# Where GpSimd's queue asks for the early gathered rows: three weight splits further forward

**Profiler page.** How to read it: one execution, slowest core, us unless ns; L and a number is a source line. 1 busy time by engine, 2 the same in 40 slices (tenths; PEclk the granted TensorE clock), 3 DMA queues, 4 the chain that set the end, 5 groups by cost and what they waited for, 6 DMA issues and landing times.

```text
span 2622.9 us, 29598 instructions
## 1 busy us (share of the span) xinstructions
PE 2339.0 (89%) x11005; PEld 1786.3 (68%) x11005; DVE 1487.4 (57%) x2697; ACT 667.5 (25%) x1421; POOL 927.9 (35%) x552
## 2 busy tenths in 40 slices
PE   6799999899789999999977777777789999999996
PEld 6699977655468879999977777777734444344442
DVE  2376654444632334999985656665445555555555
ACT  2244420123322312333433333333200000000001
POOL 8454554400014244266644444444311111111110
PEclk9799999855799999999988888888899999999998
DMA  6323233200133121366547677777899999999995
GB/s 233 107 97 109 94 127 113 89 16 16 48 94 137 49 95 64 107 230 177 171 125 289 244 267 272 271 279 262 301 357 367 360 358 360 340 362 355 353 365 207
DMA packets 192546, 541.94 MB, mean 207 GB/s; under 512 B 17057, under 2 KB 116194, under 8 KB 158882
## 3 DMA queue, kind: packets, MB, share of 16 engines
q1 hardware_dynamic: 113024, 243.30, 28.1%
q0 software_dynamic: 27776, 201.40, 20.1%
q10 hardware_dynamic: 51618, 95.52, 10.0%
HBM read 472.18 MB, written 67.67 MB: 206 GB/s over the span
## 4 chain that ended last, share of the span: by engine, by line
PE 44%; DVE 23%; DMA 22%; issue 5%; ACT 3%; POOL 3%; ACTq 1%; SPq 0%; DVEq 0%; POOLq 0%
DMA ring<-uv,place_of 20%; PE ps L578 16%; PE ps L951 7%; PE ps L903 5%; PE ps L695 4%; PE ps L927 3%; PE ps L728 3%; DVE yg L1890 2%; PE ps L557 2%; PE ps L778 2%; POOL uL L496 1%; PE ps L732 1%; DVE chosen L1965 1%; POOL wL L490 1%; DVE pickf L1964 1%
## 5 line engine op out<-in xcount | busy, mean ns | idle before, releaser
L951 PE MATMUL ps<-vraw,gf 128*128 128x512 f32 x1536 | 675.7, 601 | 42.1 <-DVE gf L2052 31.1
L951 PEld LDWEIGHTS ps<-vraw,gf 128*128 128x128 f32 x1536 | 292.7, 192 | 424.7 <-issue 367.3
L1882 DVE SCALAR_TENSOR_TENSOR ring<-ring,xn 128x1024 f32<-128x1024 f32 x192 | 249.1, 1298 | 498.1 <-DMA ring<-uv,place_of 498.0
L496 POOL TENSOR_TENSOR uL<-uraw,uH 128x1024 fp32r<-128x1024 f32 x128 | 328.6, 2571 | 344.0 <-ACT uH L1391 343.7
L504 POOL DMA_INDIRECT ring<-uv,place_of x192 | 195.4, 1018 | 657.2 <-DVE yg L1890 573.2
L903 PE MATMUL ps<-actH,uH 128*128 128x384 f32 x1024 | 351.4, 343 | 2.7 <-POOL uL L496 2.0
L486 POOL TENSOR_SCALAR wH<-raw 128x1024 fp32r<-128x1024 f32 x112 | 120.9, 1099 | 646.1 <-PE ps L578 493.3
L903 PE MATMUL ps<-actL,uH 128*128 128x384 f32 x1024 | 345.7, 338 | 0.0
L903 PE MATMUL ps<-actH,uL 128*128 128x384 f32 x1024 | 345.1, 337 | 0.0
L578 PE MATMUL ps<-actH,wH 128*128 128x288 f32 (+1 forms) x960 | 287.1, 299 | 7.0 <-DVE actL L1552 7.0
L578 PE MATMUL ps<-actH,wL 128*128 128x288 f32 (+1 forms) x960 | 285.1, 297 | 0.0
(11 more groups left out here) (290 smaller groups left out, 3311.4 us busy)
## 6 DMA issues: line engine op xcount, KB each, us to landing
uraw<-wu SPq DMA_DIRECT2D x128, 512.0 KB, 4.0
vraw<-wv SPq DMA_DIRECT2D x128, 512.0 KB, 6.9
raw<-wts SPq DMA_DIRECT2D x56, 1024.0 KB, 4.9
ge_scratch<-ge ACTq DMA_DIRECT2D x128, 192.0 KB, 4.2
c_scratch<-cst ACTq DMA_DIRECT2D x12, 2048.0 KB, 9.2
cg<-c_scratch SPq DMA_DIRECT2D x32, 768.0 KB, 9.8
ge<-ge_scratch SPq DMA_DIRECT2D x128, 192.0 KB, 7.2
xres<-x ACTq DMA_DIRECT2D x2, 2048.0 KB, 12.1
```

Of the source, the lines that this page charges most:

```text
L496: pool.tensor_tensor(uL[:, u].rearrange("p k n -> p (k n)"), uraw[:, u, :], uH[:, u].rearrange("p k n -> p (k n)").bitcast(F32), ALU.subtr ...
L951: mm = pe.matmul(bank(2 * i + half), gf[:, q % GF_RING, i * P:(i + 1) * P], vraw[:, q % V_RING, half * CHUNK:(half + 1) * CHUNK], start=q ...
L1882: ve.scalar_tensor_tensor(row, row, 1.0, xn[:, x_at, :], ALU.mult, ALU.mult, accum_out=dots[:, s:s + 1])\
```

**Old kernel.**

- median of 3 runs: 2619.72 us (2613.31 to 2626.7)
- the profiled execution's own time: 2624.7 us
- its span, first to last instruction: 2622.9 us
- PE busy over the span: 2339.0 us (89%), mean granted clock 0.92
- DVE busy over the span: 1487.4 us (57%)
- POOL busy over the span: 927.9 us (35%)
- DMA over the span: 541.94 MB, mean 207 GB/s

**Reference program.**

```
q  = xn @ w_pq                         # 8 heads, two halves each
t1, i1 = top_k(q_first  @ keys1, 16);  t2, i2 = top_k(q_second @ keys2, 16)
ts, ci = top_k(t1[:,None] + t2[None,:], 16)      # 16 of the 256 pairs
e  = i1[ci // 16] * 128 + i2[ci % 16]            # expert numbers, of 16384
g  = softmax(ts)
act = gelu(sum_d xn[t,d] * u_tab[e][d])
out = sum_k (g * act) * v_tab[e]                 # 8 heads x 16 experts for a token
y   = rmsnorm(x + out)
```

**Change tried.** One number in POOL's program. The condition asks whether split n has reached the block of a group, plus a margin; the margin goes from 4 to 1:

```
@@ -527,7 +527,7 @@
             if n == GATES_AT:
                 pool.wait_ge(gates_ready, 1)
                 two_halves(gates_of, chosen[:, DENSE, 2, :])
-            while RING <= issued < EARLY_STEPS and hot_place(hot_of_step(issued - LAG)) // 2 + 4 <= n:
+            while RING <= issued < EARLY_STEPS and hot_place(hot_of_step(issued - LAG)) // 2 + 1 <= n:
                 gather(issued)
                 issued += 1
```

**Forecast.** The gate stretch was taken as bound by the path split, gather, landing, dot, `hot`, PE, high part. Terms 377 + 16 + 25 made 418 us instead of 521.8, 104 less: 2516 us from 2619.7, range 2482 to 2585 (8 in 10).

**After the run.** Run time went down by 3.3%.

The changed kernel takes 2534.25 us (median of 4 runs, 2527.56 to 2535.91) against 2621.14 for the kernel before (4 runs). The ratio is 0.9666, with a 95% interval from 0.9635 to 0.9697: some 87 us less, where 104 had been forecast. A second set of runs of the same kernel gave 2534.2 and a ratio of 0.9647 (0.9612 to 0.9682).

A forecast was written before the change was run, and what follows sets the result against it.

The forecast's parts named there:

- The stretch and its bound: Only the up stage's stretch with gates is slack, PE busy 426 of 541 us; the down stage stays at 707.
- When the gather goes out: In POOL's queue, gathers are issued once their buffer is free: 0 to 9.2 us gained each, nothing for 11 of 60.
- The path of the ring: Loop of sum, gather, landing, dot and `hot`: table ready at T + 23.2, PE wants it at T + 24.06.
- The splits behind the waiting gather: POOL holds back later splits until the gather is out; PE stands 0.7 to 1.0 us each, up to 16 us.
- rival D: POOL held at gathers starves PE of low parts if landings exceed 13.9 us: 15 us slower, 2635; chance 0.07.
- The 2 MB stores: In the up stage, each of 11 or 12 gate-table stores makes one gather land late: 25 us in all.
- DVE and POOL side by side: Dots beside splits slow down, 1.5 us each if so; nothing at least, by the skill's rule stage 418 to 430.
- The sum: For the stage with gates: 377 + 16 + 25 = 418 us instead of 521.8, 104 us less.
- The floor by bytes: The stretch with gates moves 134.83 MB, at 352 to 363 GB/s taking 371 to 383 us.
- A: Rival: the stage reaches its floors, landings stay 8.2, stores fall into gaps: 377 to 385 us, 2475 to 2483; chance 0.12.
- B: Rival: gathered rows come in a crowd, all landings 12.3 us: stage 470 us, total 2568; chance 0.17.
- C: Rival: the sum, not the place in POOL's queue, holds the gathers, so nothing moves: 2620; chance 0.04.

The follow-up runs named there:

- Margins 2 and 3: The changed kernel with 2 or 3 instead of 1 as the number at L530, which places early gathers among the splits: 2527.6 us and 2536.7 us.
- Margin 5: The kernel before with 5 instead of 4 at L530, early gathers one split further back: 2780.4 us, ratio 1.0601.
- Margin 0: The changed kernel with 0 instead of 1 at L530, early gathers one split further forward: 2627.3 us, ratio 1.0002.

**Why the prediction was right, and what it missed.**

*The stretch and its bound.* Right. All of the gain is in the stretch with the gates; the down stage takes the same time.

*When the gather goes out.* Right: every gather now waits for its sum, and follows it as soon as that is done. Margins 2 and 3 show the edge on one side: with 3 only 41 gathers still wait for their sum, and that is early enough. Margin 5 shows the slope beyond.

*The path of the ring.* It gave a table ready 0.9 us ahead of PE at a landing of 8.2. The median landing in the stage is even 6.8 us, where it was 8.1 in the stage before:

```profile
uraw<-wu SPq DMA_DIRECT2D x67, 512.0 KB, 5.9
c_scratch<-cst ACTq DMA_DIRECT2D x11, 2048.0 KB, 11.4
...
ring<-uv,place_of POOLq DMA_INDIRECT x61, 6.8
```

Why it fell stays open. It isn't only that each gather now goes out behind its own sum, for with the wait between the splits, where the stage is shorter still, the median is 7.8 us again.

*The splits behind the waiting gather.* The mechanism is right and stands as a wait of its own. It was put at up to 16 us, evenly, 0.7 to 1.0 each; it is 22.3 in 9 waits. The longest is no even hold but a late landing passed on: POOL waited 8.11 us at a gather for a sum whose dot had waited 6.63 us for rows, and PE then 6.96 for the split behind:

```profile
1681.51 1.22 DVE L1882 SCALAR_TENSOR_TENSOR ring<-ring,xn 128x1024 f32<-128x1024 f32 x1 [6.63 <-DMA ring<-uv,place_of]
...
1684.22 0.94 POOL L504 DMA_INDIRECT ring<-uv,place_of  x1 [8.11 <-DVE ps L1890]
1685.17 4.67 POOL L496 TENSOR_TENSOR uL<-uraw,uH 128x1024 fp32r<-128x1024 f32 x2
...
1687.38 3.56 DVE L1882 SCALAR_TENSOR_TENSOR ring<-ring,xn 128x1024 f32<-128x1024 f32 x1
...
1687.68 0.66 PE L903 MATMUL ps<-actH,uH 128*128 128x384 f32 x1 [6.96 <-POOL uL L496]
```

This is rival D's mechanism at single places. As a whole it did not come, since the median landing stayed far below the 13.9 us at which it would have decided. Margin 0 shows PE starved of low parts as D says, but by another hold: there the sum waits for ACT's coefficient (137.6 us), not behind a dot that waits for rows (15.4 us).

*The 2 MB stores.* Put at 25 us; without seven eighths of them the stage is 21 to 24.5 us shorter. The size came out, but in part by luck, for the loss comes by more ways than the one gather per store that was counted. The loads of `uraw` too become late (30.6 us of ACT's waits, none before), which the prediction held to be covered; PE's wait for `uL` falls from 22.3 to 7.1 us with the small stores; and 4 to 7 us are the dot at the end.

*DVE and POOL side by side.* This is the cost that was wrongly put at nothing. The prediction let it cost nothing beyond its sum and took `hot` to cover the split: "The lower bound of that cost is nothing, since `hot` covers the split in the order above." `hot` covers one split. The dot behind it mostly begins 2.2 us after the splits, and a single split is then nearly done: beside one, the dots of this stage take 1.27 to 1.36 us. Behind a gather there are often two (4.76 us) and at the end four (9.37), and the dot waits for the whole train, as the dot of 3.56 us above does. Wherever a dot began beside splits (35 places), it ended 1.08 to 1.21 us behind the last of them. 21 dots are long, together 49 us too long; breaking the trains up shortened the stage by 13 to 17 us. In the ends of the stage above it can be seen whole: a dot of 8.25 us, and the last two groups take 24.0 us instead of 16. The Trainium skill ("SBUF — State Buffer", Who interferes with whom) names this contention for a VectorE instruction with two SBUF inputs, and the rows agree in kind; it has the winner hold the access for one instruction, and here it was held over the whole train, 3.85 us beside four half instructions of 4.96 in all. The prediction gave 418 to 430 us by that rule, without a working for the 430; the measured 423.6 and 427.1 lie within.

*The sum.* 418 for the stage against 427.1 and 423.6; the medians are 104 us apart in the forecast and 87 to 91 in the runs. PE's own account of the stage shows what the sum left out. From 1355 to 1782 us it is busy 392.4 us and waits some 35: 22.3 for `uL`, 8.6 for `hot`, 3.6 for ACT. The prediction had 41 us of waiting (16 and 25), so its waits were not too few. But it took 377 us for the work, and that is 15 too little: it saw some 40 us of slow clock behind the waits of the kernel before and put none behind those that it expected to be left. (2 of the 15 are a miscount: from the first group to the last are 142 half blocks, not 47 x 3 = 141. The clock of 0.97 makes some 12, an estimate: 3% of 392.8.) The 13 to 17 us of the dots are in these numbers, as waits and as slow clock, and do not come on top of them. Outside the stage, the last store takes 12.04 instead of 9.12 us, 3 us more in a tail that was taken as only shifted, and the first profile begins its stage late.

The floor by bytes, 371 to 383 us, does not stand as it was worked. For 22 us of the stage the core moves 410 GB/s, more than each of the rates (352, 358, 363) from which the prediction worked that floor:

```profile
1418.00:1440.00 22.00, 21.14 (x139) 20.85 (x138) 18.66 (x18) 10.51 (x21) 10.01 (x6) 1.00 1.02 410
```

PE's floor was not reached either: no complete kernel came under 401 us.

*The rivals.* A (377 to 385 us) was not reached; no run has both the small stores and the wait between the splits. B did not come: the landings became shorter in the median. C is excluded by the gain itself: the sum holds 61 gathers now, where it held 11, so before it was mostly their place that held them. D is seen at single places only; margin 0 starves PE in its own way.

**What to carry to other kernels.**

A request that waits for a buffer should stand in its queue just where the buffer comes free. Placed later, it waits for the work ahead of it; placed earlier, the work behind it waits; between the edges, here three splits wide, the place hardly matters, and in these runs one step beyond either costs all of it. Count the reserve of the work behind the wait (how far the queue runs ahead of its reader) before moving one forward. And where an instruction of one engine is held for a whole train of another's, as the dots are here, a wait that breaks the train up can be worth more than the time it takes: here 13 to 17 us of the stage.

**What the runs showed that I had not expected.**

- A dot beside a train of GpSimd's splits is held for the whole train: 3.6 us for two of them, 8.25 for four, and 3.85 for four half ones. With a wait on its own semaphore between them, the dot that begins as the first of four ends takes 1.23 us.
- The same wait in the kernel before changes nothing (ratio 0.9996).
- Margin 5, one split behind the kernel before, costs 158 us, more than the three splits forward gain.
- At a DMA share of 0.91, the wait between splits with margin 2, gathers still land after 7.7 us, sooner than the 8.1 of the kernel before at 0.71.
